# Shared down products moved around the expert loop, residual kept in the sum in memory

## What was changed

The number of places stays four. Four things move:

- `sum_d` starts as x1, stored from `k.x` as each tile is normed, and is no longer filled with zeros behind the first experts' weights. It now holds x1 and not `ALPHA * x1`, so the routing weights and the shared hidden tile are divided by `ALPHA`, and the second norm's epsilon by `ALPHA` squared.
- The 16 shared down pieces leave the expert loop. Tile 0's product is formed before the first expert, into a PSUM bank of its own; tiles 1 to 7 are formed after the last expert.
- `k.x` is not used in the expert stage. The shared products are copied, half by ScalarE and half by VectorE, into `k.sums`, which lies over the places of the experts' weights, and `sum_d` is added into that by transfer. Five tiles (`AHEAD`) are copied before the norm's loop, three within it.
- The norm's gain and bias rows are loaded over the same places, once the last expert's product is done.

The diff, cut to its core:

```diff
+AHEAD = 5
...
                 sp.dma_start(k.x1_d[t * P:(t + 1) * P, :], k.x[:, t, :]).then_inc(x1_out, 16)
+                sp.dma_start(k.sum_d[t * P:(t + 1) * P, :], k.x[:, t, :]).then_inc(sum_out, 16)
...
-            sp.wait_ge(wiped, 1)
-            for t in range(T):
-                sp.dma_start(k.sum_d[t * P:(t + 1) * P, :], k.xg[:, 0].rearrange("p g w -> p (g w)")).then_inc(sum_wiped, 16)
...
+            sp.wait_ge(y_done, n_over * 2 + 2 * E)
+            sp.dma_start(g2, k.ln2_g.to_broadcast([P, D])).then_inc(ln_in, 16)
+            sp.dma_start(b2, k.ln2_b.to_broadcast([P, D])).then_inc(ln_in, 16)
...
             pool.wait_ge(y_out, n_over * 16 + 16 * E)
-            pool.wait_ge(s_read, 2 * T)
-            pool.sem_inc(all_out, 1)
             for t in range(T):
-                nc.gpsimd.dma_start(k.x[:, t, :], k.sum_d[t * P:(t + 1) * P, :], accum_op=ALU.add).then_inc(sum_in[t], 16)
+                pool.wait_ge(s_act, t + 1)
+                pool.wait_ge(s_dve, t + 1)
+                pool.sem_inc(all_out, 1)
+                nc.gpsimd.dma_start(k.sums[:, t, :], k.sum_d[t * P:(t + 1) * P, :], accum_op=ALU.add).then_inc(sum_in[t], 16)
...
+            def shared_down(t):
+                for half in range(2):
+                    cols = slice(half * 512, (half + 1) * 512)
+                    for f in range(KF):
+                        last = nc.tensor.matmul(rows[t % 2][:, cols], k.s_hT[:, f, t * P:(t + 1) * P], k.ws_dn[:, f, cols],
+                                                start=(f == 0), stop=(f == KF - 1))
                 last.then_inc(s_done, 1)
...
-                if shared is not None:
-                    shared_down(*shared)
                 turn_h(n, c + 1)
 
+            shared_down(0)
             gate_up(0, 0)
...
+            pe.wait_ge(h_done, n_over + E)
+            shared_down(1)
+            for t in range(2, T):
+                pe.wait_ge(s_act, t - 1)
+                pe.wait_ge(s_dve, t - 1)
+                shared_down(t)
...
-                    if v == 0:
-                        pick_tile(tile, ii + 1)
...
+            for t in range(AHEAD):
+                keep_shared(t)
             for t in range(T):
                 center(t)
                 if t:
                     finish(t - 1)
                 spread(t)
+                if t + AHEAD < T:
+                    keep_shared(t + AHEAD)
             finish(T - 1)
```

More of the change, by code:

```diff
@@ L1188, in mix_norm_route @@
         x1_out = sem("x1_out")
-        wiped, sum_wiped, idx_made = sem("wiped"), sem("sum_wiped"), sem("idx_made")
+        wiped, sum_out, idx_made = sem("wiped"), sem("sum_out"), sem("idx_made")
         x_back = [sem(f"x_back{t}") for t in range(T)]
@@ L1225, in _ @@
                 load_expert(sp, k, e, e)
-            load_gate_up(sp, k, RING - 1, RING - 1)
-            sp.wait_ge(wiped, 1)
-            for t in range(T):
-                sp.dma_start(k.sum_d[t * P:(t + 1) * P, :], k.xg[:, 0].rearrange("p g w -> p (g w)")).then_inc(sum_wiped, 16)
+            load_gate_up(sp, k, 3, 3)
             sp.wait_ge(where_done, 1)
@@ L1239, in _ @@
             sp.wait_ge(gu_done, 4)
-            for e in range(2, RING):
+            for e in range(2, 4):
                 load_down(sp, k, e, e)
@@ L1264, in _ @@
             pool.wait_ge(x1_out, 16 * T)
-            pool.wait_ge(sum_wiped, 16 * T)
+            pool.wait_ge(sum_out, 16 * T)
+            pool.wait_ge(wiped, 1)
             pool.wait_ge(idx_made, 1)
@@ L1494, in route @@
                 ch.link(nc.vector.reciprocal(wrec[:, :], wsum[:, :]))
-                ch.link(nc.vector.tensor_scalar(k.entry[:, t, :, 2], top_w[:, :], wrec[:, 0:1], ROUTED_SCALE, ALU.mult, ALU.mult))
+                ch.link(nc.vector.tensor_scalar(k.entry[:, t, :, 2], top_w[:, :], wrec[:, 0:1], ROUTED_SCALE / ALPHA, ALU.mult, ALU.mult))
             def place(t):
@@ L1512, in hidden @@
                 ch.link(nc.vector.tensor_tensor(out, sig[:, n % 2, :], p_m[:, n % 2, 0:512], ALU.mult))
-                nc.vector.tensor_tensor(out, out, p_m[:, n % 2, 512:D], ALU.mult).then_inc(h_done, 1)
+                nc.vector.scalar_tensor_tensor(out, out, 1.0 / ALPHA, p_m[:, n % 2, 512:D], ALU.mult, ALU.mult).then_inc(h_done, 1)
             gelu_product(nc, k, 0).then_inc(s_done, 1)
@@ L1590, in moe_experts @@
         idx = sb("idx", [P, 6, NQ + 1], i32)
-        s_tile = sb("s_tile", [P, KF, P], f32)
-        g2, junk = [k.glu_w[:, 2 * i:2 * i + 2, :].rearrange("p a b -> p (a b)") for i in range(2)]
-        b2 = sb("b2", [P, D], f32)
+        g2, b2, junk = k.ln_rows
         tot = sb("tot", [P, 2, T], f32)
@@ L1602, in moe_experts @@
         p_s = ps("p_s", [P, 2, 512])
-        x_halves = k.x[:, :, :].rearrange("p t (h w) -> p (t h) w", h=2)
+        rows = [p_s[:, :, :].rearrange("p h n -> p (h n)"), p_gu[:, :, :].rearrange("p h n -> p (h n)")]
         y_out = sem("y_out")
@@ L1617, in moe_experts @@
         idx_seen, y_taken, all_out = sem("idx_seen"), sem("y_taken"), sem("all_out")
-        s_done, s_read, s_picked = sem("s_done"), sem("s_read"), sem("s_picked")
+        s_done, s_act, s_dve = sem("s_done"), sem("s_act"), sem("s_dve")
         ln_in, own = sem("ln2_in"), sem("ln2_own")
@@ L1626, in _, with next_expert @@
         def _(sp):
+            def next_expert(v, e):
+                sp.wait_ge(gu_done, e - (RING - 1))
+                load_gate_up(sp, k, v, e)
+                sp.wait_ge(y_done, e * 2 - (2 * RING - 2))
+                load_down(sp, k, v, e)
             with sp.Fori(1, E // RING) as ee:
                 for v in range(RING):
[L1629 to L1633, removed]
+                    next_expert(v, ee * RING + v)
+            for e in range(E // RING * RING, E):
+                next_expert(e % RING, e)
             def load_over(j, v):
@@ L1639, in load_over @@
                 load_expert(sp, k, v, expert)
-            load_over(0, 0)
-            sp.dma_start(g2[:, :], k.ln2_g.to_broadcast([P, D])).then_inc(ln_in, 16)
-            sp.dma_start(b2[:, :], k.ln2_b.to_broadcast([P, D])).then_inc(ln_in, 16)
+            load_over(0, E % RING)
             n_over = sp.value_load(k.n_over[0:1, 0:1], min_val=0, max_val=OVER)
@@ L1646, in _ @@
                 with sp.If(n_over > j):
-                    load_over(j, j)
+                    load_over(j, (E + j) % RING)
             with sp.Fori(1, OVER // RING) as round_, sp.If(n_over > round_ * RING):
@@ L1650, in _ @@
                     with sp.If(n_over > round_ * RING + v):
-                        load_over(round_ * RING + v, v)
-            sp.wait_ge(k.gu_in[0], 32 * (E // RING + 1))
-            sp.wait_ge(k.dn_in[0], 16 * (E // RING + 1))
+                        load_over(round_ * RING + v, (E + v) % RING)
+            sp.wait_ge(k.gu_in[E % RING], 32 * (E // RING + 1))
+            sp.wait_ge(k.dn_in[E % RING], 16 * (E // RING + 1))
+            sp.wait_ge(y_done, n_over * 2 + 2 * E)
+            sp.dma_start(g2, k.ln2_g.to_broadcast([P, D])).then_inc(ln_in, 16)
+            sp.dma_start(b2, k.ln2_b.to_broadcast([P, D])).then_inc(ln_in, 16)
             sp.wait_ge(xg_in[E % SEATS], 16 * NQ * (E // SEATS + 1))
@@ L1657, in _ @@
                 sp.wait_ge(out_done, t + 1)
-                sp.dma_start(out[t], k.x[:, t, :]).then_inc(out_sent, 16)
+                sp.dma_start(out[t], k.sums[:, t, :]).then_inc(out_sent, 16)
             sp.wait_ge(out_sent, 16 * T)
@@ L1760, in down, with step @@
                     last.then_inc(y_done, 1)
[L1762 to L1770, removed]
+            def shared_down(t):
[4 more added lines that the diff above has]
+                                                start=(f == 0), stop=(f == KF - 1))
                 last.then_inc(s_done, 1)
-            def step(n, c, first=False, shared=None):
+            def step(n, c, first=False):
                 gate_up(n, c + 1)
                 down(n, c, first)
-                if shared is not None:
-                    shared_down(*shared)
                 turn_h(n, c + 1)
+            shared_down(0)
             gate_up(0, 0)
@@ L1783, in _ @@
             step(0, 0, first=True)
-            step(0, 1, shared=(0, None))
-            with pe.Fori(0, T - 1) as n:
+            step(0, 1)
+            with pe.Fori(0, (E - 4) // RING) as n:
                 for v in range(RING):
[L1787 to L1794, removed]
+                    step(n, v + 2)
+            last = (E - 4) // RING
+            step(last, 2)
+            step(last, 3)
+            down(last, 4)
             n_over = pe.value_load(k.n_over[0:1, 0:1], min_val=0, max_val=OVER)
@@ L1819, in keep_y @@
                 nc.scalar.activation(y[:, u, 0:512], p_y[:, 0:512], ACT.Copy, scale=k.block_w[:, bass.ds(col, 1)]).then_inc(y_act, 1)
-            def pick_tile(tile, piece):
-                act.wait_ge(s_done, piece)
-                nc.scalar.activation(s_tile[:, :, :], k.s_hT[:, :, bass.ds(tile * P, P)], ACT.Copy).then_inc(s_picked, 1)
```

(39 more changed lines are left out.)

## The program it belongs to

```python
ALPHA = 2 ** 0.25     # DEEPNORM_ALPHA; SEQ 1024, D 1024, 64 experts, TOP_K 6, D_EXPERT 256
x1  = LN(alpha * x + mix)
...
# _moe(x1): every token goes to 6 of 64 experts, and to one shared expert
top_w = top_w / (top_w.sum(-1) + 1e-20) * ROUTED_SCALE
y_rows[block] = (silu(xb @ we_gate[e]) * (xb @ we_up[e])) @ we_down[e] * wrow   # blocks of 128 rows
routed = zeros.at[row_tok].add(y_rows)
shared = (silu(xt @ ws_gate) * (xt @ ws_up)) @ ws_down
out = LN(alpha * x1 + routed + shared, ln2_g, ln2_b)      # eps 1e-5
```

## Baseline

| | before |
|---|---|
| time, 3 runs | 1485.46 us median (1482.43 to 1877.62) |
| profiled execution, its own time | 1482.62 us |
| profiled execution, span in the trace | 1480.9 us |
| TensorE busy in the span | 1382.8 us (93%) |
| VectorE / ScalarE / GpSimd busy | 798.8 / 372.6 / 619.9 us |
| chain of work that ended last: transfers / TensorE | 41% / 5% of the span |
| first gate product of the expert stage starts | 710.73 us |
| first scatter with add issued | 734.5 us |
| last scatter issued / landed | 1438.38 / 1444.68 us |

### One profiled run, no edit

How to read it: one execution, slowest core, us unless ns; L and a number is a source line. 1 busy time by engine, 2 the same in 40 slices (tenths; PEclk the granted TensorE clock), 3 DMA queues, 4 the chain that set the end, 5 groups by cost and what they waited for, 6 DMA issues and landing times.

```text
span 1480.9 us, 16979 instructions
## 1 busy us (share of the span) xinstructions
PE 1382.8 (93%) x5222; PEld 716.8 (48%) x5222; DVE 798.8 (54%) x1420; ACT 372.6 (25%) x752; POOL 619.9 (42%) x594
## 2 busy tenths in 40 slices
PE   7999999999997999998799999999999999999960
PEld 4444666666664455553344444444444444444420
DVE  3576999999987148883333333343333333333326
ACT  0314656666555112210010110101101101011005
POOL 0008445666500003353554554554554455545521
PEclk9999999999999999999899999999999999999995
DMA  9506100100134700056599999999999999999958
GB/s 239 81 29 76 20 16 13 20 17 15 44 101 132 280 29 30 29 213 255 184 352 368 374 365 370 368 364 372 371 364 361 370 373 366 358 373 367 321 97 227
DMA packets 116411, 322.17 MB, mean 218 GB/s; under 512 B 46470, under 2 KB 66590, under 8 KB 91394
## 3 DMA queue, kind: packets, MB, share of 16 engines
q1 hardware_dynamic: 91794, 257.80, 47.7%
q0 software_dynamic: 24560, 63.65, 18.1%
HBM read 276.45 MB, written 51.72 MB: 222 GB/s over the span
## 4 chain that ended last, share of the span: by engine, by line
DMA 41%; PE 5%; issue 3%; DVE 2%; POOLq 0%; ACT 0%; DVEq 0%; ACTq 0%
DMA sum_d<-moe_y,moe_idx 41%; PE moe_p_gu L1737 3%; PE moe_p_y L1757 1%; DVE all_x_sb L1981 1%; DVE all_x_sb L1976 1%; DMA all_x_sb<-sum_d 0%; DVE moe_y L1904 0%; DVE moe_xgT L1887 0%; PE moe_p_s L1769 0%; POOLq L1666 0%; PE moe_p_h L1745 0%; ACT mixers_glu_w L1872 0%; POOLq L1665 0%; ACT L1866 0%; ACT mixers_glu_w L1861 0%
## 5 line engine op out<-in xcount | busy, mean ns | idle before, releaser
L1670 POOL DMA_INDIRECT shared_xg<-x_d,moe_idx x240 | 243.6, 1015 | 106.9 <-issue 53.8
L1757 PE MATMUL moe_p_y<-mixers_ring_b,moe_hT 128*128 128x512 f32 x520 | 233.9, 592 | 0.9 <-DVE moe_hT L1898 0.9
L1737 PE MATMUL moe_p_gu<-mixers_ring_b,moe_xgT 128*128 128x512 f32 x512 | 225.0, 592 | 0.0
L1681 POOL DMA_INDIRECT sum_d<-moe_y,moe_idx x65 | 105.6, 1624 | 240.8 <-DMA sum_d<-moe_y,moe_idx 190.4
L1887 DVE STREAM_TRANSPOSE moe_xgT<-shared_xg 128x1024 f32<-128x1024 f32 x65 | 131.8, 2028 | 87.7 <-DMA shared_xg<-x_d,moe_idx 75.6
L1757 PEld LDWEIGHTS moe_p_y<-mixers_ring_b,moe_hT 128*128 128x128 f32 x520 | 98.7, 190 | 125.0 <-issue 123.9
L1904 DVE TENSOR_SCALAR moe_y<-moe_p_y,shared_block_w 128x512 f32<-128x512 f32 x65 | 48.8, 751 | 187.6 <-DMA sum_d<-moe_y,moe_idx 92.7
L1737 PEld LDWEIGHTS moe_p_gu<-mixers_ring_b,moe_xgT 128*128 128x128 f32 x512 | 95.1, 191 | 107.1 <-issue 107.1
L1250 POOL DMA_INDIRECT slot_d<-all_entry,all_dest_i x48 | 48.4, 1009 | 218.6 <-DVE all_dest_i L1507 206.4
L1813 ACT ACTIVATE moe_sig<-moe_p_gu 128x256 f32<-128x256 f32 x65 | 24.9, 383 | 446.9 <-PE moe_p_gu L1737 430.6
L1737 PE MATMUL moe_p_gu<-mixers_ring_a,moe_xgT 128*128 128x512 f32 x272 | 122.5, 604 | 11.2 <-DVE moe_xgT L1887 11.2
(11 more groups left out here) (331 smaller groups left out, 1996.6 us busy)
## 6 DMA issues: line engine op xcount, KB each, us to landing
mixers_ring_b<-in_we_down_dram SPq DMA_DIRECT2D x65, 1024.0 KB
mixers_ring_b<-in_we_gate_dram SPq DMA_DIRECT2D x32, 1024.0 KB
mixers_ring_b<-in_we_up_dram SPq DMA_DIRECT2D x32, 1024.0 KB
mixers_ring_a<-in_we_gate_dram SPq DMA_DIRECT2D x17, 1024.0 KB
mixers_ring_a<-in_we_up_dram SPq DMA_DIRECT2D x17, 1024.0 KB
mixers_o<-in_we_gate_dram SPq DMA_DIRECT2D x16, 1024.0 KB
mixers_o<-in_we_up_dram SPq DMA_DIRECT2D x16, 1024.0 KB
all_x_sb<-in_x_dram SPq DMA_DIRECT2D x32, 128.0 KB, 8.9
```

The source lines that it names most:

```text
L1670: nc.gpsimd.indirect_dma_start(xg[:, u, g, :], None, k.x1_quarters, bass.IndirectOffsetOnAxis(ap=idx[:, c, g:g + 1], axis=0), bounds_check ...
L1681: nc.gpsimd.indirect_dma_start(k.sum_d[:, :], bass.IndirectOffsetOnAxis(ap=idx[:, c, NQ:NQ + 1], axis=0), y[:, u, :], None, compute_op=ALU ...
L1737: last = nc.tensor.matmul(p_gu[:, u, :], xgT[:, u, kk, :], k.moe_gu[v][:, :, kk * F:(kk + 1) * F], start=(kk == 0), stop=(kk == KD - 1))
L1757: last = nc.tensor.matmul(p_y[:, half * 512:(half + 1) * 512], hT[:, u, kk, :], k.moe_dn[v][:, kk * D + half * 512:kk * D + (half + 1) * 512],
```

## Expected

TensorE and a serial scatter chain on full DMA engines were taken to bound the expert loop almost equally. Terms of -2, -1 and +2.3 us gave about -1, with another 2 us leaned faster: 1482 us, range 1466 to 1490.

## On the chip

New time over old: 1.0055, so slower.

| | before | after |
|---|---|---|
| time, median of 20 runs | 1484.36 us (1480.59 to 1877.62) | 1492.2 us (1489.43 to 1496.11) |
| ratio to before, 95% interval | 1 | 1.0055 (1.0046 to 1.0064) |
| profiled execution, its own time | 1482.62 us | 1493.54 us |
| profiled execution, span | 1480.9 us | 1491.3 us |
| TensorE busy in the span | 1382.8 us | 1401.4 us |

The kernel became 7.8 us slower (the one time of 1877.62 us is a disturbed run, which the ratio leaves out). The two profiled executions lie 10.4 us apart in span; 2.4 us of that is there before anything of the change has run (VectorE's first norm operation starts at 513.60 us before and at 515.99 us after).

The account below looks back on a forecast made before the run.

Parts of the forecast that it names:

- The loop keeps its pace: Expert loop: 27.5 us leaves TensorE, but no bytes leave the full DMA engines, so scatters stay 11.04 us apart.
- The 2 us for the first few experts: Start of the expert loop: only the first few experts get shorter, before scatters take over as the limit; 2 us gained.
- the 2 us for a more even flow: Expert loop: a TensorE that runs ahead evens out late gathers; another 2 us leaned to the fast side.
- The zeros taken from behind the weights bring 2 us: Before the first expert: moving 4 MB of zeros may bring table and first gathers some 2 us earlier.
- Tile 0's product, ahead of the first expert: Before the loop: two pieces or 3.44 us, partly in an idle gap, take back about 1 us.
- The end gets 2.3 us longer: Behind the loop: seven tiles' products mostly overlap other work, but three copies enter VectorE's in-order norm, adding 2.3 us.
- seven tiles of 3.44 us: Behind the loop: 24 us of TensorE work runs mostly while the last scatter lands and the norm works.
- The loads of gain and bias: End of the loop: these loads meet the last scatter; no size was given.
- The three copies inside VectorE's norm: Second norm: three copies of 0.75 us enter VectorE's in-order work, adding 2.3 us.
- The strongest way named: Expert loop: DMA engines not full, loop follows TensorE at 10.53 us, kernel near 1460 us; no separate chance given.
- The slower case, a tail that serialises: Behind the loop: the tail serialises and the kernel takes some 1495 us; slower was given chance 0.02.

## Review

### Why the prediction was wrong, and what in it was right

The prediction was 1482 us, at most 1490, with the loop almost unchanged and the end 2.3 us longer. The time was 1492.2 us, 7.8 us over the kernel before. The step that failed is the end.

**The main cause of the measured outcome.** Work was taken off TensorE in a loop that its transfers hold, so nothing came back, and the moved work and two moved loads then delayed the second norm. The loop is held by its bytes, about 4.06 MB an expert (368 GB/s x 11.04 us): with 0.5 MB of them left out, an expert took 10.53 us, TensorE's own time, and the changed kernel 1464.47 us. With the shared pieces taken out, scatters still came every 11.04 us (63 gaps, 737.62 to 1433.42 us) against 11.06 us before, and TensorE ran 233 matmuls in 100 us instead of 247. Behind the loop the shared products started 9.06 us late, behind tests for overflow blocks, and held the second norm, and the loads of the norm's gain and bias rows collided with the last scatter; together they made the norm start 5.6 us later. With the tests left out, the rows loaded early and tile 0's product moved behind the second expert, the norm started where it did before and the kernel took 1487.56 us. The 24 us of products themselves then cost the norm's start nothing.

**The loop keeps its pace: right in the mechanism, but its small gains did not come.** The prediction said that 27.5 us less of TensorE's work would leave the spacing of the scatters at 11.04 us, since the DMA engines are full. The spacing held. With the wait of each scatter for the one before it taken out, the rate was 234 matmuls in 100 us against 233 and an expert took 10.93 us against 11.04; with 0.5 MB less to load an expert the changed kernel went from 1492.2 to 1464.47 us and an expert took 10.53 us, TensorE's own time. So bytes hold the loop, not the order of the scatters. The 2 us for the first few experts and the 2 us for a more even flow did not come: up to the second-last scatter the whole change was worth 0.2 us.

The Trainium skill, on the page "DMA: Bandwidth & Descriptors" (Issuing engines are not separate DMA queues), says that transfers started by different engines end up on the same 16 DMA engines and interleave. The trace agrees: sync-issued weights and GpSimd-issued transfers share 368 GB/s, and a scatter takes 10.4 us to land beside the weights, against 6.0 to 6.4 us at the end of the kernel before (the last four, from 1417 us on), when the weights are in.

**The zeros taken from behind the weights bring 2 us: wrong, no gain.** The zeros did not hold the first expert's start: VectorE's first transpose of gathered rows starts 195.1 us behind its first norm operation before (513.60 to 708.66 us) and 195.0 us after (515.99 to 711.02 us). What does hold it was not followed. Tile 0's product, ahead of the first expert, was put at 1 us net, of 3.44 us; counted the same way, the first scatter was issued 0.7 us later, and the loop, held by bytes, absorbed it. That the net size was near is in part luck: the product took 5.94 us, most of it at a granted clock of 0.50, but the first gate product behind it then took 6.88 us instead of 9.97.

**The end gets 2.3 us longer: the step that failed.** Behind the second-last scatter it became 8.2 us longer. The step had three parts.

- That seven tiles of 3.44 us would run "mostly while the last scatter lands" took for granted that TensorE starts them when its last expert is done. It started 9.06 us later, because tests for overflow blocks that these inputs do not have stood between. Before the change they cost nothing on TensorE, since nothing of TensorE's came behind them. With the tests left out on TensorE, ScalarE and VectorE the first product started at once, and the kernel took 1489.59 us.
- The loads of gain and bias "meet the last scatter" was written down without a price, so it stood in the sum at nothing. Its price was 3.6 us on the last scatter: the gap to the one before fell from 11.06 to 7.5 us with the loads moved early. By itself that edit left the time at 1493.01 us, as the late products held the norm just as long.
- The three copies inside VectorE's norm were put at 2.3 us. The norm became 2.4 us longer, 32.4 against 30.0 us. The copies take 0.69 us each there. In size this term came out as predicted, but the copies were not tried by themselves, and with the same three copies in it the norm took 31.5 us in the run with the tests left out, the rows early and tile 0's product behind the second expert; so the cause of the whole 2.4 us is not shown.

**The other side.** The strongest way named was that the DMA engines are not full and the loop follows TensorE at 10.53 us. The run without the wait between scatters spoke against it: an expert took 10.93 us and not 10.53, and the landing time stayed at 10.4 us. With 0.5 MB less to load an expert the loop did follow TensorE at 10.53 us. The slower case, a tail that serialises, was given 1495 us and almost no weight; in a milder form it is what happened.

### What to carry to other kernels

Before moving work off an engine, ask what holds the stage it leaves and what holds the place it goes to. An engine that is 100% busy may still have nothing to give: here taking 27.5 us of TensorE work out of a stage full of transfers brought 0.2 us up to the second-last scatter, and once 0.5 MB an expert were gone the same change brought 27.4 us in the loop. Behind the loop the 24 us of moved work fitted beside the last scatter and the norm; what cost time was that it started 9.06 us late and that two loads met a scatter. Read the instruction stream between the last use of an engine and its new work too, branches included, since tests at the end of an engine's program cost nothing only until something is put behind them. And when one edit that removes a real delay changes no time, look for a second holder of the same wait and take both away before dropping the theory.

### What the runs showed of the hardware that was not expected

- Tests whose bodies are all skipped are dear. 14 tests and 11 turns of a loop, with the bodies that they skip, kept TensorE for 9.06 us, the same number kept ScalarE for 5.58 us, and a shorter series, 12 tests and 7 turns, VectorE for 5.29 us. The load of the value that they test stayed in the kernel without the tests, and there TensorE was not idle. The Trainium skill, on the page "Advanced Engine Details and Errata" (Control Flow Timing), gives about 108 ns for a compare-and-branch; 25 of them would be 2.7 us, an estimate by that page. The trace shows more than three times that, and the measurement decides; what the rest is made of no run here tells apart.
- Behind those 9.06 us without work TensorE's first eight matmuls took 5.31 us, and the next eight 3.43 us; the granted clock was 0.50 (1.2 GHz) from 1442 to 1446 us and 1.00 (2.4 GHz) from 1446 to 1452 us. With no idle time before them the first eight took 3.43 us as well, at a granted clock of 1.00.
- Two loads of 0.5 MB issued right behind a scatter with add of 0.5 MB delayed the next scatter from 7.5 to 11.06 us behind it. With the loads 3.4 us behind a scatter (issued at 1404.14 us), in the changed kernel with fewer bytes, the next one came after 6.9 us (1400.79 to 1407.72 us) and the first transfer of the sum 7.4 us behind that: the same bytes, issued 3 us later against the scatters, cost nothing that shows.
